# State steps of a linear-attention unit moved into the round of the next unit

**Profiler page.** The page is one execution under the profiler, slowest core; times in us unless marked ns, Lnnn a source line. Parts: engine busy times, 40 slices in busy tenths (PEclk is TensorE's granted clock), DMA queues, the critical chain, the costliest instruction groups (busy, mean ns, idle before and its releaser), DMA issues.

```text
span 2264.1 us, 56869 instructions; the slowest of 8 cores (2251.3 to 2264.2 us)
## 1 busy us (share of the span) xinstructions
PE 1926.3 (85%) x21771; PEld 1104.5 (49%) x21771; DVE 1394.4 (62%) x3839; ACT 1223.1 (54%) x3103; POOL 824.0 (36%) x1626
## 2 busy tenths in 40 slices
PE   2897888789998997799888888788988898889986
PEld 1464444565544463345444454444444555445554
DVE  2664666555667665566666575665666766655654
ACT  3454555675555555566545555555555556545551
POOL 1342333443344432343343332243343342444421
PEclk8998999768999998899999998898998899989998
DMA  8368345995555547445453647444644545554463
GB/s 168 57 119 155 60 62 91 152 152 86 94 89 91 85 76 160 65 78 83 78 94 65 131 78 141 78 72 74 111 70 74 105 78 95 96 98 79 76 101 103
DMA packets 100019, 216.19 MB, mean 95 GB/s; under 512 B 43145, under 2 KB 45346, under 8 KB 99718
## 3 DMA queue, kind: packets, MB, share of 16 engines
q0 software_dynamic: 50320, 168.05, 45.6%
q1 hardware_dynamic: 49430, 44.49, 8.5%
HBM read 364.69 MB, written 15.86 MB: 168 GB/s over the span
## 4 chain that ended last, share of the span: by engine, by line
PE 63%; ACT 11%; DVE 10%; issue 7%; DMA 5%; POOL 4%; DVEq 0%; SPq 0%; ACTq 0%; POOLq 0%
PE ps L189 58%; PE ps L195 4%; DVE s_dense L215 2%; ACT L198 2%; ACT s_dense L198 2%; ACT s_XZY L201 1%; ACT s_R L198 1%; PE ps L192 1%; DVE s_xt L215 1%; ACT s_WT L201 1%; DMA s_dense<-rdd 1%; DMA mv<-s_dense 1%; DVE s_XZY L212 1%; ACT s_xnb L198 1%; DMA s_ring<-wall 1%
## 5 line engine op out<-in xcount | busy, mean ns | idle before, releaser
L189 PE MATMUL ps<-s_xnT,s_ring 128*128 128x256 bf16 (+1 forms) x4384 | 935.1, 351 | 34.7 <-DVE s_dense L215 21.7
L189 PEld LDWEIGHTS ps<-s_xnT,s_ring 128*128 128x128 bf16 x4384 | 390.0, 103 | 256.4 <-issue 54.5
L201 ACT CAST s_XZY<-ps 128x256 bf16<-128x256 f32 (+2 forms) x816 | 255.9, 335 | 258.6 <-PE ps L189 257.2
L231 POOL DMA_DIRECT2D s_ring<-wall x288 | 166.3, 578 | 582.7 <-PE ps L189 558.4
L212 DVE TENSOR_TENSOR s_XZY<-ps,s_XZY 128x128 bf16<-128x128 f32 (+1 forms) x672 | 175.2, 284 | 146.5 <-ACT s_XZY L201 113.1
L189 PE MATMUL ps<-s_XZY 64*64 64x64 bf16 (+1 forms) x4704 | 185.2, 210 | 86.6 <-DVE s_XZY L212 44.8
L198 ACT ACT_TABLE_LOAD x147 | 188.6, 1283 | 118.0 <-PE ps L189 94.0
L189 PEld LDWEIGHTS ps<-s_XZY 64*64 64x64 bf16 x4704 | 130.2, 111 | 214.7 <-DVE s_XZY L212 145.6
L198 ACT ACTIVATE s_dense<-ps 128x512 f32<-128x512 f32 (+3 forms) x208 | 116.5, 565 | 133.6 <-PE ps L189 119.4
L215 DVE SCALAR_TENSOR_TENSOR s_dense<-s_dense,ps 128x512 f32<-128x512 f32 (+1 forms) x168 | 109.9, 654 | 120.6 <-ACT s_dense L198 79.7
L212 DVE TENSOR_TENSOR s_U<-ps,s_kn 64x128 bf16<-64x128 f32 x256 | 73.6, 287 | 163.7 <-PE ps L192 161.5
(11 more groups left out here) (257 smaller groups left out, 4239.3 us busy)
## 6 DMA issues: line engine op xcount, KB each, us to landing
s_ring<-wall POOLq DMA_DIRECT2D x288, 512.0 KB, 6.0
s_xt<-xall SPq DMA_DIRECT2D x34, 512.0 KB, 9.4
y<-s_xt SPq DMA_DIRECT2D x17, 512.0 KB, 3.9
s_R<-ck POOLq DMA_DIRECT2D x16, 512.0 KB, 8.2
s_R<-cv POOLq DMA_DIRECT2D x8, 512.0 KB, 9.5
s_dense<-cv POOLq DMA_DIRECT2D x8, 512.0 KB, 10.4
s_dense<-rdd SPq DMA_DIRECT2D x16, 256.0 KB, 6.9
s_R<-swkv SPq DMA_DIRECT2D x16, 256.0 KB, 5.6
```

What stands on the lines that cost most here:

```text
L189: return self.put(self.e.matmul(out, lhsT, rhs, start=start, stop=stop))
L201: return self.put(self.e.copy(out=out, in_=in_))
L231: return self.e.dma_start(out=out, in_=in_)
```

**Timings so far.**

| what | value |
|---|---|
| times of 3 runs | 2263.09, 2272.17, 2273.89 us |
| the profiled execution: its own time; its span | 2265.32 us; 2264.1 us |
| TensorE matmul, weight load | 1926.3 us (85%), 1104.5 us (49%) |
| VectorE; ScalarE; GpSimd | 1394.4 us (62%); 1223.1 us (54%); 824.0 us (36%) |
| granted TensorE clock, mean of the cores | 0.921 to 0.928 |
| chain of waits, by engine | PE 63%, ACT 11%, DVE 10%, issue 7%, DMA 5%, POOL 4% |
| ScalarE table loads | 147, 188.6 us |

**Reference program.**

```python
def _wkv_step(S, inp):
    r, w, k, v, kk, a = inp
    sa = jnp.einsum('bhvk,bhk->bhv', S, kk)
    S = (S * w[:, :, None, :] - sa[..., None] * (kk * a)[:, :, None, :]
         + v[..., None] * k[:, :, None, :])
    o = jnp.einsum('bhvk,bhk->bhv', S, r)
    return S, o

def _rwkv7(p, prev_row, wkv_state, mu, w0, w_up, a0, a_up, k_k, k_a, r_k, ln_g, ln_b):
    ...
    s_final, o = lax.scan(_wkv_step, wkv_state.astype(jnp.float32), seq)
    ...
    mean = jnp.mean(o, axis=-1, keepdims=True)
    var = jnp.mean(jnp.square(o - mean), axis=-1, keepdims=True)
    o = ((o - mean) * lax.rsqrt(var + GN_EPS) * ln_g.reshape(RWKV_HEADS, RWKV_HEAD)
         + ln_b.reshape(RWKV_HEADS, RWKV_HEAD))
    o = o + jnp.sum(r * k * r_k, axis=-1, keepdims=True) * v
    return o.reshape(b, t, D_RWKV), p[:, -1], s_final
```

**Modification.** The state steps of a unit move from places 11.8, 13.6, 15.4, 17.2 of its own round to 20.6, 23.4, 26.2, 29.0, which is 0.6 to 9.0 of the next round, among the solve stages of the next unit. The solve stages move from 1.25 to 2.1 planned units apart, the two values of h from 0.6 to 1.0 apart, and h = 1 goes first. The filler places, formerly behind each solve stage and state step, are now spread evenly at 0.66. The group norm moves from 0.1 to 13 of the round behind to 11.2 to 17, and with it the place of the norms' logarithm from 12.5 to 16.0. The results of the solve (`tok`, `SBK`, `XZY`, `WT`) get a second buffer, the inputs of the solve (`BTt`, `KTt`, `VTt`, half of `AR`) lose theirs, the ring goes from 7 slots to 6, the group norm gets a PSUM bank of its own (6). The product that was copied by itself to `LV` is now copied together with Y in one wider copy.

```diff
-NS = 7
+NS = 6
...
 def stage_at(k):
-    return 3.4 + 1.25 * k
+    return 4.2 + 2.1 * k
 def chain_at(c):
-    return 11.8 + 1.8 * c
...
+    return 20.6 + 2.8 * c
+LN_AT = 16.0
+OPEN = [round(0.3 + 0.66 * q, 2) for q in range(30)]
+SPARE = [z for q, z in enumerate(OPEN) if q % 6 != 3]
...
     def merge_r(self, p):
-        ready = UNITS[LAST[p]].at + 20.0 + 18.0 if p < NP - 1 else T_END + 18.0
+        ready = UNITS[LAST[p]].at + 42.0
...
     def scan_head(u):
...
-        for h in range(2):
-            yield 2.3 + 0.7 * h
+        for h in (1, 0):
+            yield 2.3 if h else 3.3
             E.wait_ge(S["dve_sc"], (g, "sk", h))
             for G in range(nG):
                 for x in range(2):
-                    ins = mm(SH[h][HS(x), G * 64:G * 64 + 64], K.SBK[HS(x), h, G, 0:64], K.i64b[HS(x), :])
+                    o = SH[h][HS(x), G * 128:G * 128 + 128]
+                    mm(o[:, 0:64], XZY[HS(x), 2 * h + G, 0:64], K.i64b[HS(x), :])
+                    ins = mm(o[:, 64:128], SBK[HS(x), h, G, 64:128], tok[HS(x), G, 3, HS(h)])
...
         for k in range(NK):
-            for h in range(2):
-                yield stage_at(k) + 0.6 * h
+            for h in (1, 0):
+                yield stage_at(k) + 1.0 * (1 - h)
...
     def scan(u):
...
         for c in range(4):
...
             yield chain_at(c)
             if c == 0:
                 E.wait_ge(S["act_sc"], (g, "wt", 1))
+                if g >= 1:
+                    E.wait_ge(S["dve_sc"], (g - 1, "end"))
+                    E.wait_ge(S["dve_po"], (g - 1, "ot"))
...
+            open_(C[:, G * 128:G * 128 + 128], K.WT[par][:, G, :, :].rearrange("p x t -> p (x t)"), M0[:, :], False, True).then_inc(
+                S["pe_sc"].up((g, "U", c)), 1)
...
-            yield chain_at(c) + 0.7
+            yield chain_at(c) + 1.3
             E.wait_ge(S["dve_sc"], (g, "u", c))
...
     def post(u):
...
-        yield 3.85
+        yield 13.30
```

More of the change, by code:

```diff
@@ L273, in stage_at @@
 def stage_at(k):
-    return 3.4 + 1.25 * k
+    return 4.2 + 2.1 * k
 def chain_at(c):
-    return 11.8 + 1.8 * c
[L281 to L286, removed]
+    return 20.6 + 2.8 * c
+LN_AT = 16.0
+OPEN = [round(0.3 + 0.66 * q, 2) for q in range(30)]
+SPARE = [z for q, z in enumerate(OPEN) if q % 6 != 3]
+FREE = [3.35, 5.25, 5.9, 7.5, 9.4, 10.6, 12.5, 16.8, 18.9, 19.5]
 def round_of(z):
     return max([-20.0] + [t for t in STARTS if t <= z])
[L293 to L299, removed]
 def next_free(z):
@@ L311, in quiet @@
 def quiet(z):
-    return min(t for t in STARTS if t > z) + 2.36 if -20.0 <= z < T_END else z + 0.9
+    return min(t for t in STARTS if t > z) + 5.3 if -20.0 <= z < T_END else z + 0.9
 def open_places():
@@ L340, in __init__ @@
         self.xuse, self.xload, self.wuse, self.side = [], {}, {}, []
-        self.states = [(u.at + 17.6 + 0.8 * q, u.g, q) for u in UNITS if u.sample for q in range(4)]
+        self.states = [(u.at + 37.0 + 0.8 * q, u.g, q) for u in UNITS if u.sample for q in range(4)]
         self.places = open_places()
@@ L605 @@
 PLAN = Plan()
-T_FIN = max(T_END, PLAN.end(("cv", NP - 1, 7, "B")) - 14.0)
+T_FIN = max(T_END + 1.6, PLAN.end(("cv", NP - 1, 7, "B")) - 14.0)
 def taps_at(p, j):
@@ L613, in taps_at @@
         return z + 0.75, z + 0.95
-    z = next_free(behind(PLAN.end(("cv", p, j, "C")) + 0.15) + 0.5)
+    z = next_free(PLAN.end(("cv", p, j, "C")) + 0.15 + 0.5)
     return z, next_free(z + 0.1)
 def den_at(p, h):
-    return behind(PLAN.end(("mm", p, h, "den")) + 0.15)
+    return PLAN.end(("mm", p, h, "den")) + 0.15
 def in_order(streams):
@@ L1068, in scan @@
         g, par, j = u.g, u.par, u.j
-        AR, M0 = K.AR[par], K.M0[j % 2]
-        S0, MB, O = ps[3], (ps[6], ps[5]), ps[7]
+        R, M0, SBK, XZY, tok = K.AR[:, 1 + u.tri, :], K.M0[j % 2], K.SBK[par], K.XZY[par], K.tok[par]
+        C, O = ps[3], ps[7]
         open_ = E.mm_open
         yield from scan_head(u)
[L1073 to L1099, removed]
         for c in range(4):
@@ L1102, in scan @@
             cc = slice(c * 64, c * 64 + 64)
+            rows = slice(0, 64) if x == 0 else slice(0, 128)
+            Mo = C[:, 256 + c * 64:320 + c * 64]
             yield chain_at(c)
@@ L1114, in scan @@
-            rows = slice(0, 64) if x == 0 else slice(0, 128)
-            yield chain_at(c) + 0.7
+                if g >= 1:
+                    E.wait_ge(S["dve_sc"], (g - 1, "end"))
+                    E.wait_ge(S["dve_po"], (g - 1, "ot"))
+                if u.first:
+                    E.wait_ge(S["act_sc"], (g, "m0"))
+            elif c == 2:
+                E.wait_ge(S["dve_sc"], (g, "ns", 0))
+            else:
+                E.wait_ge(S["dve_sc"], (g, "m0", c - 1))
+            for h in range(2):
+                open_(C[HS(x), G * 128 + 64 * h:G * 128 + 64 * h + 64], XZY[HS(x), 2 * h + G, 64:128], XZY[HS(x), 2 * h + G, 192:256],
+                      h == 0, False)
@@ L1116, in scan @@
+            open_(C[:, G * 128:G * 128 + 128], K.WT[par][:, G, :, :].rearrange("p x t -> p (x t)"), M0[:, :], False, True).then_inc(
+                S["pe_sc"].up((g, "U", c)), 1)
+            if c > 0:
+                E.wait_ge(S["pe_sc"], (g, "O", c - 1))
+            for h in range(2):
+                mm(O[HS(h), cc], tok[HS(x), G, 3, HS(h)], SBK[HS(x), h, G, 128:192], True, False)
+            mm(O[:, cc], M0[:, :], R[:, cc], False, False)
+            yield chain_at(c) + 1.3
             E.wait_ge(S["dve_sc"], (g, "u", c))
@@ L1117, in scan @@
             for h in range(2):
-                ins = mm(MB[c % 2][HS(h), cc], K.tok[rows, G, 1, HS(h)], K.U[rows, G, HS(h)], False, True)
+                mm(Mo[HS(h), :], tok[rows, G, 2, HS(h)], tok[rows, G, 3, HS(h)], True, False)
+            for h in range(2):
+                ins = mm(Mo[HS(h), :], tok[rows, G, 1, HS(h)], K.U[rows, G, HS(h)], False, True)
             ins.then_inc(S["pe_sc"].up((g, "M", c)), 1)
             for h in range(2):
-                ins = mm(O[HS(h), cc], K.U[HS(x), G, HS(h)], K.SBK[HS(x), h, G, 64:128], False, True)
+                ins = mm(O[HS(h), cc], K.U[HS(x), G, HS(h)], SBK[HS(x), h, G, 0:64], False, True)
@@ L1122, in scan @@
             ins.then_inc(S["pe_sc"].up((g, "O", c)), 1)
-            if c < 3:
-                early(c + 1)
     def scan_sample(u):
         g, par, j = u.g, u.par, u.j
-        AR = K.AR[par]
-        S0, S1, S2, S3, O = ps[3:8]
-        yield -1.0
+        R, SBK, XZY, tok, WT = K.AR[:, 1 + u.tri, :], K.SBK[par], K.XZY[par], K.tok[par], K.WT[par]
+        C, O = ps[3], ps[7]
+        yield from scan_head(u)
+        yield 15.6
         E.wait_ge(S["sin"], ("in", j))
-        E.wait_ge(S["dve_sc"], (g - 1, "end"))
@@ L1133, in scan_sample @@
         for half in range(2):
+            if half == 0:
+                E.wait_ge(S["dve_sc"], (g - 1, "end"))
+            else:
+                yield 16.2
+                E.wait_ge(S["dve_po"], (g - 1, "ot"))
             for bb in range(8):
-                ins = tr(ps[4 + half][:, bb * 64:(bb + 1) * 64], K.Sin[0:64, 8 * half + bb, :], K.ident[0:64, 0:64])
+                ins = tr((C, O)[half][:, bb * 64:(bb + 1) * 64], K.Sin[0:64, 8 * half + bb, :], K.ident[0:64, 0:64])
             ins.then_inc(S["pe_sc"].up((g, "st", half)), 1)
-        yield -0.5
@@ L1138, in scan_sample @@
[L1138 to L1141, removed]
+        yield 21.5
+        E.wait_ge(S["dve_sc"], (g, "ms", 0))
+        for x in range(2):
+            if x == 1:
+                E.wait_ge(S["pe_sc"], (g, "Uu"))
             for h in range(2):
-                ins = mm(bank[HS(h), 0:64], K.LV[HS(x), 2 * h, :], K.XZY[HS(x), 2 * h, 64:128], True, False)
-        ins.then_inc(S["pe_sc"].up((g, "Uv")), 1)
@@ L1145, in scan_sample @@
-        yield 8.5
+                ins = E.mm_open(C[HS(h), 64 * x:64 * x + 64], XZY[HS(x), 2 * h, 192:256], XZY[HS(x), 2 * h, 64:128], x == 0, False)
+            ins.then_inc(S["pe_sc"].up((g, "Uv" if x else "Uu")), 1)
+        yield 23.0
         E.wait_ge(S["pe_sc"], (g, "Uv"))
         E.wait_ge(S["act_sc"], (g, "msb", 1))
-        for x, bank in ((0, S0), (1, S3)):
-            E.wait_ge(S["act_sc"], (g, "wt", x))
+        E.wait_ge(S["act_sc"], (g, "wt", 1))
+        for x in range(2):
             for bb in range(8):
@@ L1490, in prep @@
         else:
-            eo = K.EB[u.par][:, :, 1:129]
+            eo = K.EB[:, :, 1:129]
             src = K.s[:, N].rearrange("p (b t) -> p b t", t=128)
-            if g >= 2 and not K.units[g - 2].sample:
-                E.wait_ge(S["dve_sc"], (g - 2, "end"))
-                E.wait_ge(S["pool_pr"], (g - 2, "R"))
+            if g >= 1:
+                E.wait_ge(S["dve_pr"], (g - 1, "A"))
+                E.wait_ge(S["pool_pr"], (g - 1, "R"))
         act(eo, src, AF.Exp, scale=-C0).then_inc(up((g, "E")), 1)
@@ L1542, in scan @@
         g, par, j, nG, NK = u.g, u.par, u.j, u.n // 128, 3 if u.sample else 6
-        S0, SH, S3 = ps[3], (ps[4], ps[5]), ps[6]
```

(130 more changed lines are left out.)

254 lines of the change are left out of this document (103 added, 151 removed).

**Effect.** Change in run time: +3.6%.

The change makes the kernel slower: 2375.08 us median of 4 runs against 2273.03 us, and the ratio of time after to time before is 1.0358, 95% interval [1.0309, 1.0408], which is about 81 us. (The median holds executions in which the cores of one die had a lower granted clock; the ratio leaves them out. The profiled execution took 2353.97 us.)

What follows compares the result with a forecast made beforehand. The prediction took TensorE's in-order queue, busy 1926.3 of 2264.1 us, as the bound. Its sum was 2272 - 98 (shorter waits) + 20 (coupled streams) + 5 (tail) = 2199 us, given as 2200 us, range 2145 to 2290 us.

Steps and rivals of the forecast that it cites:

- Matmuls, copies and table loads hardly change in number: Whole kernel: operation counts stay about the same, dense filler matmuls at 30 places a round before and after; no time added.
- the gain is only in the waits: TensorE's queue: only its waits can shrink; six rows for the solve and state steps total 157.7 of 337.8 us left.
- gain of 98 us from shorter waits: TensorE's waits: 38.5 us on s_WT, 45 us in the solve and 15 us between state steps, together 98 us saved.
- 45 us expected: Solve's waits on s_XZY: stages move from 1.25 to 2.1 planned units apart, saving half of 89.4 us, 45 us.
- 11 of 38.5: Wait on s_WT, first state step behind the copies ending the solve: all 38.5 us was expected to go.
- most of a round: Slack the change was said to give s_WT, between the solve's end and the first state step; credited with 38.5 us.
- 15 us less was expected: Waits on s_U and s_M between state steps: steps move from 1.8 to 2.8 apart, saving half of 29.8 us.
- allowance of 20 us for coupled streams: Two dependent streams share one in-order queue on three engines, each able to stop the other: 0.3 us for 64 units.
- 5 us for the tail: Kernel's end: last unit's state steps fall behind its round, last merge starts 4 planned units later; about 5 us added.
- A smaller ring should cost little: Ring cut from 7 slots to 6: little cost expected, no time given in the sum.
- strongest way to the other side: Even filler makes four state steps each delay the solve 0.6 us in 64 units: 154 us, some 2330; slower's chance 0.22.

**Why the prediction was wrong.**

The main cause of the slowdown (1.0358 times the time before, about 81 us) is that TensorE changes between array shapes, the rows*columns that a matmul uses, half again as often: 3755 times for 2474, with the same 21771 matmuls. Its busy time grew by 123.1 us (1926.3 to 2049.4), 0.096 us for each of the 1281 added changes, while its idle time fell by 34.3 us. In the traces a dense matmul of 512 columns is followed after 216 ns by one of its own shape and after 309 ns by one of another. The Trainium skill says in "TensorEngine Tiling (Array Packing)", section Key Properties, that "Changing tiling mode (not just tile) drains the TensorE"; the trace agrees as far as each change of shape has a price in it, those 93 ns.

The larger part of it is shown by a run. In each state step the change put two small 64x64 products between two products on the whole array. With these two products moved ahead of the pair (and the wait that belongs to them), the kernel took 1.0123 times the time before instead of 1.0358: about 53 of the 81 us, for 512 changes. That the other 769 added changes, mostly from dense work between the two halves of each solve stage, cost in the same way is argued from busy time and not shown in time: with the halves side by side as well, 138 added changes are left and busy time is 1951.3 us, 25.0 us above the kernel before, but idle time is 369.7 us and the kernel took 1.0182 times the time before.

Point by point:

- "Matmuls, copies and table loads hardly change in number", and "the gain is only in the waits": the count is right and the conclusion is the step that failed. The prediction priced only waits and held busy time fixed at 1926.3 us. The term that it put at nothing is 123 us of busy time, and the whole diff had it in view: a product with `HS(h)` slices between two with all 128 rows, and filler places between the halves of a stage.
- The gain of 98 us from shorter waits was too large. All idle time fell by only 34.3 us. On the solve's tile the waits went from 89.4 to 59.2 us (30 of the 45 us expected), while two waits at the solve's start grew, for the copy s_tok from 0.3 to 9.9 us and for s_SBK from 0.6 to 7.3 us. On s_WT, the copies that end the solve, they went from 38.5 to 27.7 us (11 of 38.5): the state step hardly waits for them (1.1 us), but the next unit's transposes do (26.6 us), since they reuse the PSUM bank that the copy reads. The slack of "most of a round" was misread as well: the solve's last products stand at 17.0 and the first state step at 20.6, 3.6 of the 20 planned units. On the state steps they rose from 29.8 to 45.5 us (15 us less was expected; a row of 6.8 us on s_M was left out of the 29.8): the third step now waits for one more VectorE operation, Mst, 25.2 us in all. The code puts the state's product and the steps' U in one bank now; that this forces the wait is argued from the code and not tested.
- The waits at the end of the solve move and do not vanish. In the kernel with the grouped state step, four VectorE operations of other units were moved behind the solve's last additions: the wait on s_XZY fell from 57.2 to 32.3 us, that on s_WT rose from 28.4 to 46.6 us, and the time stayed (1.0137 for 1.0123). With the group norm's logarithm and table loads also moved behind the copies of WT the kernel took 1.0742 times the time before.
- The allowance of 20 us for coupled streams can't be separated in the traces; since total idle time fell, it is not the main cause. The 5 us for the tail did not come: the last product with WT starts 46.0 us before the end of the kernel, where it was 49.4 us before the change. The first one starts later, at 107.5 us instead of 98.0.
- "A smaller ring should cost little": TensorE's waits for the ring's loads rose from 3.8 to 12.0 us. No run put the seventh slot back, so what of this is the ring's doing is open.
- The "strongest way to the other side", state steps holding up the solve, gave 2330 us and is near the measured time by accident. It named the even spread of filler, which also makes part of the added shape changes, but priced it as waiting; that would have shown as more idle time, and idle time fell.

Open: the kernel with the grouped state step is still 1.2% above the kernel before. Its 769 remaining added changes at 0.096 us would be 74 us (an estimate), against 62 us more busy time, with 15 us less idle time on the slowest core. These are sums over a whole core, and the price by busy time is not sharp: the 512 changes that the grouping took away freed 61.2 us, 0.12 us for each. No run took these changes away without also shortening the slack between the halves.

**What to carry to other kernels.**

Before small-tile matmuls are interleaved with full-array ones, count the changes of rows*columns in TensorE's queue, not only the matmuls; price each from two start-to-start times of the trace, with and without a change behind the same form. Put the small products of a step together, ahead of its full-array ones. Where a chain is spread to shorten its waits, weigh both sides: here the two halves side by side saved 43 us of busy time and cost 60 us of idle time. A wait that moves out of one row must be looked for in the next rows: here the copies of WT released the transposes instead of the state step.

**What the runs showed of the hardware.**

- A change from the full array to another shape costs about 93 ns of TensorE's time, the same behind three sizes of full-array matmul: 216 to 309 ns for 512 columns, 109 to 202 ns for 256, 56 to 149 ns for 128 (medians where nothing waits and the granted clock is full). It counts as busy, not as idle, in the profile.
- In the kernel before, a product that waits for one issued just ahead of it in TensorE's own queue starts 266 ns after that one (median of 192), of which only 63 ns count as idle; small 64x64 products that do not wait so start 3 to 39 ns apart (the middle 80% of them). Where the product waited for is long done, the wait costs nothing that the trace shows: behind the 128-column product with WT it starts after 159 ns, as a change of shape alone makes it (149 to 159 ns).
